# Expert loop of a two-layer backbone step: first pair's slot weights and mixed gate row made during its up products, offsets read ahead of the activation's wait

## The chip, the cores and the metric

The kernel runs on one core of a Trainium2 chip. The metric is device time in microseconds (us) of one execution, inputs and outputs in HBM. Below, PE is TensorE, DVE is VectorE, ACT is ScalarE, POOL is GpSimd and SP is the engine whose queue issues most transfers.

## The reference

One inference step of a two-layer backbone over 384 tokens of width 1024 (128 context tokens and 256 latent ones). Each layer has a mixer (GLA in layer 0, mLSTM in layer 1) and then a mixture of 32 experts, of which each token uses two. All is float32. What matters here is the expert part:

```python
comb = jnp.sum(jax.nn.one_hot(eid, N_EXPERTS, dtype=F32) * (gw[:, None] * top_p)[..., None], axis=1)
a = jnp.einsum("nd,edf->nef", hf, w_gate)
u = jnp.einsum("nd,edf->nef", hf, w_up)
hid = jax.nn.silu(a) * u * comb[..., None].astype(h.dtype)
return jnp.einsum("nef,efd->nd", hid, w_down).reshape(B, T, D)
```

Its result is multiplied by a gate row (one for context tokens, one for latent tokens), added to the scaled input and layer-normalised.

## The kernel before

**The pairs.** Routing sorts the tokens by expert, and `xg` holds the sorted token columns. Experts are taken two at a time: 16 pairs per layer, with 64 slots for each expert. A pair i goes through these steps, spread over the engines:

- DVE `bring_x(i)` reads the two experts' offsets from `offi` into registers (L2338, `value_load`), waits until the up products of the pair before are done (`gu_ready`), and copies two blocks of 64 token columns into `xs` (L2335).
- PE `up_first(i)` and `up_second(i)` make the gate and up products of both experts into bank 6 (16 products each, L1229); the second signals `gu_ready`. `up_first` waits for `xs`, for `ya_sb` (bank 6 emptied of the down products of an earlier pair) and for weights; `up_second` waits for its own weights.
- ACT `gate(i)` makes the activation (L1775, `sg_ready`), DVE `keep_hidden(i)` multiplies it with the up half (L2370, `hid_ready`), PE turns it (L1238), ACT `keep_hidden(i)` copies the turned block (L1779, `ht_sb`), and PE `down` makes two halves of 512 columns into banks 6 and 7 (L1246).
- DVE `pair_weights(i)` finds for each slot which token it holds and with which weight (L2422 to L2439, from `qrow`); its two sums tell how much of a slot is latent and how much context. ACT `mix_gates(i)` scales one gate row by the first sum (L1802); DVE `mix_context(i)` adds the other row times the second (L2382). DVE `keep_y(i)` multiplies the down products by this mixed row (L2375; the first half signals `ya_sb`).
- ACT `cut_rows`, DVE `cut_y` and PE `add_parts` split the result in two and add it to the tokens' sums through a one-hot product (L1789, L2405, L1253).

**What sets the order.** Each engine runs its own list in the order in which it is written, and semaphores join the lists. For pairs 2 to 14 of a layer the order stands in a hardware loop (`Fori`); pairs 0 and 1 and the last one are written out. PE does, for pair i: `up_first(i)`, turn of i-1, `up_second(i)`, adding of i-2, `down(i-1)`. For pair 1 nothing stands between `up_second(1)` and `up_first(2)` but two products that start sums (L1280), and between `down(0)` and `up_first(1)` nothing stands.

**Weights.** A pair needs six pieces of 1 MB. SP issues them in one queue (`bring`, L514): the first up halves of pair i when `up_first(i-1)` has read the ring, the second when `gu_ready` of i-1 comes, the down pieces when the down products of i-1 are done. Three pieces of pair 1 go to spare tiles early (L545, L548).

**Before the loop.** DVE makes the list of overfull experts (to L2449), then waits for the rows of the gate (`rows_in`, transfers issued by POOL at L614 and L615), and only then takes up `keep_hidden(0)`. `qrow` is complete when ACT signals `xg_ready` (L1768).

Of the kernel before, what the change touches and what calls it, by code (L numbers as in the profile page):

```python
# [43 lines left out]
NS = 2 * N  # L44
# [4 lines left out]
G = 2  # L49
# [116 lines left out]
def backbone_step(nc, A, O):  # L166
    ctx = ExitStack()
    with ctx:
        def sb(name, shape, dt=F32):
            return ctx.enter_context(nc.sbuf_tensor(name, shape, dt))  # L170
# [199 lines left out]
        offi = sb("offi", [1, NE], I32)  # L370
# [1116 lines left out]
        def _(act):  # L1487
# [185 lines left out]
            for l in range(DEPTH):  # L1673
                if l == 0:
# [12 lines left out]
                    for d in range(2):  # L1687
                        for h in range(H // 2):
                            i = d * H + h
# [83 lines left out]
                def gate(i):  # L1773
                    act.wait_ge(S["gu_ready"], i + (p0 + 1))
                    f(sg, bank[6][:, 0:DE], ACT.Silu).then_inc(S["sg_ready"], 1)  # L1775

                def keep_hidden(i, place=hidT):
                    act.wait_ge(S["ht_ready"], i + (p0 + 1))
                    f(place.rearrange("p a b -> p (a b)"), bank[7][:, 0:FE * P], ACT.Copy).then_inc(S["ht_sb"], 1)  # L1779

                def cut_rows(i):

                    first = isinstance(i, int) and i == 0
                    if not first:
                        act.wait_ge(S["comb_done"], i + p0)
                    for y in range(2):
                        c = slice(y * HALF, (y + 1) * HALF)
                        act.wait_ge(S[("ya_sb", "yb_sb")[y]], i + (p0 + 1))
                        f(hi[0][:, c], ysb[:, 1, c], ACT.Copy).then_inc(S["y_cut"], 1)  # L1789
# [8 lines left out]
                def mix_gates(i):  # L1798

                    act.wait_ge(S["cw_step"], i * 6 + 6 * (p0 + 1))  # L1800
                    last = isinstance(i, int) and i == NPAIR - 1
                    f(mixed[last], gate_row[:, 1, :], ACT.Copy, scale=wsum[last][0]).then_inc(S["gate_mix"], 1)  # L1802

                gate(0)
                keep_hidden(0)
                mix_gates(0)
                cut_rows(0)
                gate(1)
                mix_gates(1)
# [38 lines left out]
        def _(dve):  # L1848
            steps = [0]

            def own(ins):

                steps[0] += 1
                ins.then_inc(S["dve_step"], 1)
                dve.wait_ge(S["dve_step"], steps[0])
# [211 lines left out]
            for l in range(DEPTH):  # L2067
                if l == 0:
# [8 lines left out]
                    for d in range(2):  # L2077
                        for h in range(H // 2, H):
                            i = d * H + h
# [254 lines left out]
                def take(off, u):  # L2334
                    return dve.tensor_copy(xs[:, :, u * CAP:(u + 1) * CAP], xg[:, :, bass.ds(off, CAP)])  # L2335

                def bring_x(i):
                    off = [dve.value_load(offi[0:1, bass.ds(i * G + u, 1)], min_val=0, max_val=NS) for u in range(G)]  # L2338
                    if isinstance(i, int) and i < 2:
                        dve.wait_ge(S[("xg_first", "xg_ready")[i]], l + 1)  # L2340
                    if not (isinstance(i, int) and p0 + i == 0):
                        dve.wait_ge(S["gu_ready"], i + p0)
                    for u in range(G):
                        ins = take(off[u], u)
                    ins.then_inc(S["xs_ready"], 1)

                bring_x(0)
                if l == 0:
                    mod_columns(1, 2)

# [17 lines left out]
                def keep_hidden(i):  # L2368
                    dve.wait_ge(S["sg_ready"], i + (p0 + 1))
                    dve.tensor_tensor(hid, sg, bank[6][:, DE:2 * DE], ALU.mult).then_inc(S["hid_ready"], 1)  # L2370
# [15 lines left out]
                def keep_y(i):  # L2386
                    last_two = isinstance(i, int) and i == NPAIR - 2
                    mix_context(i)
                    if last_two:
                        pair_weights(NPAIR - 1)  # L2390
                    dve.wait_ge(S["ya_ready"], i + (p0 + 1))
                    gated(bank[6][:, :], 0).then_inc(S["ya_sb"], 1)
                    if last_two:
                        mix_context(NPAIR - 1)
                    dve.wait_ge(S["yb_ready"], i + (p0 + 1))
                    gated(bank[7][:, :], 1).then_inc(S["yb_sb"], 1)

                def cut_y(i):
                    if not (isinstance(i, int) and i == 0):
                        dve.wait_ge(S["comb_done"], i + p0)  # L2400
                    dve.tensor_scalar(onehot[0][:, :], cwp, 0.0, None, ALU.is_gt)
                    for y in range(2):
                        c = slice(y * HALF, (y + 1) * HALF)
                        dve.wait_ge(S["y_cut"], i * 2 + (2 * l * NPAIR + y + 1))
                        ins = dve.tensor_tensor(lo[0][:, c], ysb[:, 1, c], hi[0][:, c], ALU.subtract)  # L2405
                    ins.then_inc(S["cw_ready"], 1)
                    if not (isinstance(i, int) and i == NPAIR - 2):
                        pair_weights(i + 1)
# [12 lines left out]
                def weights(col, step, done, w=cwp):  # L2421
                    dve.tensor_copy(pcol[:, :], col).then_inc(step, 1)  # L2422
                    dve.wait_ge(step, done + 1)
                    dve.scalar_tensor_tensor(out=w, in0=qrow[:, 0, :], scalar=pcol[:, 0:1], in1=qrow[:, 2, :],
                                             op0=ALU.is_equal, op1=ALU.mult).then_inc(step, 1)
                    dve.scalar_tensor_tensor(out=ctmp, in0=qrow[:, 1, :], scalar=pcol[:, 0:1], in1=qrow[:, 3, :],
                                             op0=ALU.is_equal, op1=ALU.mult).then_inc(step, 1)
                    dve.wait_ge(step, done + 3)
                    return dve.tensor_tensor(w, w, ctmp, ALU.add)

                def pair_weights(i):

                    done = i * 6 + 6 * p0
                    last = isinstance(i, int) and i == NPAIR - 1
                    w = cwps[last]
                    weights(colq[:, bass.ds(i, 1)], S["cw_step"], done, w).then_inc(S["cw_step"], 1)
                    dve.wait_ge(S["cw_step"], done + 4)
                    dve.tensor_reduce(wsum[last][0], w[:, P:N], AX, ALU.add).then_inc(S["cw_step"], 1)
                    dve.tensor_reduce(wsum[last][1], w[:, 0:P], AX, ALU.add).then_inc(S["cw_step"], 1)  # L2439
                    if last:  # L2440
                        dve.tensor_scalar(onehot[1][:, :], w, 0.0, None, ALU.is_gt).then_inc(S["cw_ready"], 1)

                dve.wait_ge(S["list_row"], l + 1)
                own(dve.tensor_copy(xlist[:, 0:MAXL], bank[7][:, 0:MAXL]))
                own(dve.tensor_scalar(xlist[:, MAXL:2 * MAXL], bank[7][:, MAXL:2 * MAXL], float(NS), None, ALU.add))
# [4 lines left out]
                                             op0=ALU.mult, op1=ALU.add))  # L2450
                dve.sem_inc(S["lists"], 1)
                dve.wait_ge(S["rows_in"], 32 * (2 * l + 2))
                keep_hidden(0)
                bring_x(1)
                pair_weights(0)
                keep_y(0)
                cut_y(0)
                keep_hidden(1)
                bring_x(2)
                with dve.Fori(2, NPAIR - 1) as i:  # L2460
                    keep_hidden(i)
                    bring_x(i + 1)
                    keep_y(i - 1)
                    cut_y(i - 1)
                keep_hidden(NPAIR - 1)
# [8 lines left out]
                with dve.If(n_ext > 0):  # L2474
                    with dve.Fori(0, n_ext) as i:
                        off = dve.value_load(xlisti[0:1, bass.ds(i + MAXL, 1)], min_val=0, max_val=NS)
# [138 lines left out]
```

## Time and profile before

| | |
|---|---|
| median of 3 runs | 1139.62 us (1132.14 to 1140.8) |
| profiled execution | 1142.95 us, span 1141.2 us |
| PE | 1047.4 us busy, 92% |
| DVE | 515.7 us busy, 45% |
| ACT | 317.7 us busy, 28% |
| POOL | 97.3 us busy, 9% |
| transfers | 328.08 MB, mean 287 GB/s |
| mean granted TensorE clock | 0.971 |

Busy PE is not PE at its peak, and a share of the whole span hides that stages differ: the mixers keep PE busy with few bytes, the expert loops (some 325 to 580 us and 855 to 1110 us of the span) move most of the bytes. The difference between the profiled time and its span, 1.75 us, lies around the first and last instruction.

### The profile page before, as it was taken

Reading aid. Unit: us, or ns where it says so; the run is one execution under the profiler, and the core shown is the slowest. Engines: PE = TensorE matmul, PEld = TensorE weight load, DVE = VectorE, ACT = ScalarE, POOL = GpSimd, SP = SyncE. Lnnn points to the kernel's source line nnn. Section 1 sums busy time; section 2 is a strip of 40 time slices with the busy share of each in tenths; the row PEclk is TensorE's granted clock in tenths of the full one; section 3 lists DMA queues with packets and bytes.
Section 4 is the critical chain, followed back from the end, with each engine's and each line's share of the span. In section 5 each row is a group of like instructions: output and inputs, shape, how many; then the busy total and the mean of one; then the engine's idle time right before and its main releaser. Section 6 shows DMA issues by size and latency. Waiting matters only on the chain.

```text
span 1141.2 us, 13425 instructions
## 1 busy us (share of the span) xinstructions
PE 1047.4 (92%) x4516; PEld 501.1 (44%) x4516; DVE 515.7 (45%) x1188; ACT 317.7 (28%) x546; POOL 97.3 (9%) x169
## 2 busy tenths in 40 slices
PE   6999999999988999999969999999978999999995
PEld 3444534444543333333435656645553433333442
DVE  2374232336553554555674123212765345555455
ACT  1343321222431222222233334341252122221223
POOL 4000000013230000000031000000430000000000
PEclk9999999999899999999989999999969999999998
DMA  9994447493598999999852313213468899999973
GB/s 368 421 398 184 194 194 271 172 412 145 235 359 337 416 419 421 422 422 420 347 223 117 128 58 138 74 37 119 167 256 369 312 420 422 418 418 422 422 306 115
DMA packets 51305, 328.08 MB, mean 287 GB/s; under 512 B 6144, under 2 KB 8784, under 8 KB 14528
## 3 DMA queue, kind: packets, MB, share of 16 engines
q1 hardware_dynamic: 44672, 299.92, 65.3%
q0 software_dynamic: 4832, 20.68, 4.8%
q10 hardware_dynamic: 1760, 6.94, 1.6%
q8 instruction: 24, 0.39, 0.1%
q14 instruction: 17, 0.14, 0.0%
HBM read 320.64 MB, written 6.88 MB: 287 GB/s over the span
## 4 chain that ended last, share of the span: by engine, by line
PE 60%; DMA 28%; DVE 5%; issue 3%; ACT 2%; SPq 2%; POOL 0%; DVEq 0%; ACTq 0%; POOLq 0%
PE bank L768 34%; DMA ring<-in_w_moe 22%; PE bank L1229 13%; DMA ring<-in_w_mod 4%; PE bank L794 3%; PE bank L1246 2%; PE bank L1253 2%; DMA ring<-in_w_out 1%; SPq L514 1%; PE bank L1288 1%; DVE zT L1919 1%; DMA region<-h_store,toki 1%; PE bank L1206 1%; DVE lstat L1922 1%; PE bank L1297 1%
## 5 line engine op out<-in xcount | busy, mean ns | idle before, releaser
L1229 PE MATMUL bank<-ring,region 128*64 128x512 f32 x976 | 225.3, 595 | 25.9 <-DMA ring<-in_w_moe 23.2
L768 PE MATMUL bank<-ring,hT 128*128 128x512 f32 x336 | 148.1, 596 | 0.0
L1229 PEld LDWEIGHTS bank<-ring,region 128*64 128x64 f32 x976 | 73.3, 137 | 147.5 <-issue 146.4
L1246 PE MATMUL bank<-ring,region 128*64 128x512 f32 x512 | 116.5, 598 | 0.9 <-ACT region L1779 0.9
L768 PEld LDWEIGHTS bank<-ring,hT 128*128 128x128 f32 x336 | 63.0, 190 | 77.8 <-issue 76.7
L768 PE MATMUL bank<-ring,region 128*128 128x512 f32 x192 | 85.4, 597 | 4.9 <-ACT region L1737 1.6
L1789 ACT ACTIVATE hi<-region 128x512 fp32r<-128x512 f32 x60 | 37.7, 630 | 169.8 <-DVE region L2375 169.8
L768 PE MATMUL bank<-hT,ring 128*128 128x384 f32 x224 | 77.5, 499 | 1.2 <-DMA ring<-in_w_in 1.2
L2370 DVE TENSOR_TENSOR region<-region,bank 128x256 f32<-128x256 f32 x32 | 13.5, 421 | 139.9 <-ACT region L1775 139.9
L1253 PE MATMUL bank<-hi,onehot 128*128 128x512 f32 x180 | 73.9, 410 | 0.0
L1253 PE MATMUL bank<-lo,onehot 128*128 128x512 f32 x180 | 70.6, 392 | 0.0
L2375 DVE TENSOR_TENSOR region<-bank,region 128x512 f32<-128x512 f32 x60 | 41.3, 691 | 49.8 <-PE bank L1246 49.6
L1246 PEld LDWEIGHTS bank<-ring,region 128*64 128x64 f32 x512 | 34.2, 137 | 66.8 <-issue 65.1
L1802 ACT ACTIVATE region<-region 128x1024 f32<-128x1024 f32 x30 | 34.4, 1148 | 93.3 <-DVE region L2439 93.3
L768 PEld LDWEIGHTS bank<-ring,region 128*128 128x128 f32 x192 | 35.5, 190 | 47.5 <-issue 42.8
L768 PEld LDWEIGHTS bank<-hT,ring 128*128 128x128 f32 x224 | 42.4, 194 | 30.9 <-issue 5.9
L1527 ACT ACTIVATE region<-bank 128x512 f32<-128x512 f32 x24 | 14.3, 596 | 127.0 <-PE bank L768 127.0
L768 PE MATMUL bank<-region 64*128 64x256 f32 (+6 forms) x264 | 47.8, 398 | 0.8 <-DVEq L1885 0.4
L1253 PEld LDWEIGHTS bank<-hi,onehot 128*128 128x128 f32 x180 | 33.8, 188 | 30.8 <-issue 22.7
L2335 DVE COPY region<-region 128x512 f32 x67 | 25.8, 425 | 44.2 <-issue 37.7
L2382 DVE SCALAR_TENSOR_TENSOR region<-region 128x1024 f32<-128x1024 f32 x30 | 38.4, 1280 | 2.4 <-ACT region L1802 2.4
L2198 DVE TENSOR_TENSOR region<-region,bank 128x384 f32<-128x384 f32 x8 | 4.4, 554 | 77.3 <-PE bank L768 77.1
(355 smaller groups left out, 1288.9 us busy)
## 6 DMA issues: line engine op xcount, KB each, us to landing
ring<-in_w_moe SPq DMA_DIRECT2D x195, 1024.0 KB, 8.6
ring<-in_w_mod SPq DMA_DIRECT2D x42, 1024.0 KB, 11.1
ring<-in_w_in SPq DMA_DIRECT2D x21, 1024.0 KB, 8.1
region<-in_w_mod SPq DMA_DIRECT2D x5, 1024.0 KB, 13.8
ring<-in_w_out SPq DMA_DIRECT2D x4, 1024.0 KB, 7.3
ring<-in_w_out SPq DMA_DIRECT2D x8, 512.0 KB, 7.5
region<-gate_store POOLq DMA_DIRECT2D x4, 1024.0 KB, 7.7
region<-in_lnrows POOLq DMA_DIRECT2D x4, 1024.0 KB, 10.6
```

Of the source, the lines that this page charges most:

```text
L768: ins = pe.matmul(out, lhsT, rhs, start=start, stop=stop, skip_group_check=True)
L794: ins = pe.matmul(b[c * P // CT:(c + 1) * P // CT, :], scT[:, k, :], w[:, c, :], start=k == 0, stop=k == KD - 1, skip_group_check=True)
L1229: ins = pe.matmul(bank[6][u * CAP:(u + 1) * CAP, :], xs[:, k, u * CAP:(u + 1) * CAP], places[u][:, at:at + 2 * DE], start=k == 0, stop=k = ...
L1246: ins = pe.matmul(bank[6 + y][u * CAP:(u + 1) * CAP, :], turned[:, f, u * CAP:(u + 1) * CAP], w, start=f == 0, stop=f == FE - 1, skip_grou ...
L1253: return pe.matmul(bank[2 * t + y][:, :], onehot[last][:, t * P:(t + 1) * P], part[last][:, c], start=False, stop=False, skip_group_check= ...
L1527: ins = f(both[:, :, 0:DV], o[:, :].rearrange("p (a c) -> p a c", a=2), ACT.Copy)
L1789: f(hi[0][:, c], ysb[:, 1, c], ACT.Copy).then_inc(S["y_cut"], 1)
L1802: f(mixed[last], gate_row[:, 1, :], ACT.Copy, scale=wsum[last][0]).then_inc(S["gate_mix"], 1)
L2335: return dve.tensor_copy(xs[:, :, u * CAP:(u + 1) * CAP], xg[:, :, bass.ds(off, CAP)])
L2370: dve.tensor_tensor(hid, sg, bank[6][:, DE:2 * DE], ALU.mult).then_inc(S["hid_ready"], 1)
L2375: return dve.tensor_tensor(ysb[:, 1, c], b, mixed[last][:, c], ALU.mult)
L2382: dve.scalar_tensor_tensor(out=mixed[last], in0=gate_row[:, 0, :], scalar=wsum[last][1], in1=mixed[last], op0=ALU.mult, op1=ALU.add).then_ ...
```

## The change

`mix_gates(0)` moves on ACT from behind `keep_hidden(0)` to ahead of it. On DVE `pair_weights(0)` moves from behind `bring_x(1)` to ahead of `keep_hidden(0)`, with a wait for `xg_ready`, which `bring_x(1)` had (and still has). `bring_x` is cut in two: `places_of` reads the offsets, `bring_x` takes them. The reading now stands ahead of the wait for the list (pair 1) or ahead of `keep_hidden` (pairs 2 to 15, in the hardware loop too). Nothing is computed in another way.

```diff
                 gate(0)
+                mix_gates(0)
                 keep_hidden(0)
-                mix_gates(0)
                 cut_rows(0)
...
-                def bring_x(i):
-                    off = [dve.value_load(offi[0:1, bass.ds(i * G + u, 1)], min_val=0, max_val=NS) for u in range(G)]
+                def places_of(i):
+                    return [dve.value_load(offi[0:1, bass.ds(i * G + u, 1)], min_val=0, max_val=NS) for u in range(G)]
+
+                def bring_x(i, off):
...
-                bring_x(0)
+                bring_x(0, places_of(0))
...
+                off = places_of(1)
                 dve.wait_ge(S["list_row"], l + 1)
...
                 dve.wait_ge(S["rows_in"], 32 * (2 * l + 2))
+                dve.wait_ge(S["xg_ready"], l + 1)
+                pair_weights(0)
                 keep_hidden(0)
-                bring_x(1)
-                pair_weights(0)
+                bring_x(1, off)
                 keep_y(0)
                 cut_y(0)
+                off = places_of(2)
                 keep_hidden(1)
-                bring_x(2)
+                bring_x(2, off)
                 with dve.Fori(2, NPAIR - 1) as i:
+                    off = places_of(i + 1)
                     keep_hidden(i)
-                    bring_x(i + 1)
+                    bring_x(i + 1, off)
                     keep_y(i - 1)
                     cut_y(i - 1)
```

## Rows read from the trace of the kernel before

**Rows 1.** The page: bytes moved in 40 equal slices of the span, GB/s.

```profile
GB/s 368 421 398 184 194 194 271 172 412 145 235 359 337 416 419 421 422 422 420 347 223 117 128 58 138 74 37 119 167 256 369 312 420 422 418 418 422 422 306 115
```

**Rows 2.** Busy time by stretch: stretch, length, engines, then clock, DMA share, GB/s.

```profile
396.00:546.00 150.00, 140.96 (x626) 59.09 (x625) 76.22 (x151) 30.63 (x50) 0.00 (x0) 1.00 1.01 421
```

**Rows 3.** The chain that ended last, steady loop: start, length, what.

```profile
395.56 10.39 DMA ring<-in_w_moe
```

**Rows 4.** Waits, 396 to 546 us: who for whom, total us, times, longest.

```profile
PE bank L1229 <- DMA ring<-in_w_moe: 9.0, 10, 0.9
```

**Rows 5.** The chain that ended last, first pairs of both layers.

```profile
342.85 3.06 issue
...
357.65 3.66 PE bank L1229 x16
...
872.86 2.91 issue
875.77 8.80 PE bank L1229 x32
...
887.58 3.65 PE bank L1229 x16
```

**Rows 6.** Timeline of layer 0's pair 0 on DVE and ACT: start, length, what.

```profile
333.33 0.49 ACT L1766 ACTIVATE region<-bank 128x384 f32<-128x384 f32 x1 [0.15 <-PE bank L768]
...
334.47 0.17 DVE L2449 SCALAR_TENSOR_TENSOR colx<-bank,colx 128x11 f32<-128x11 f32 x1
...
337.26 0.38 ACT L1775 ACTIVATE region<-bank 128x256 f32<-128x256 f32 x1 [2.05 <-PE bank L1229]
337.75 0.42 DVE L2370 TENSOR_TENSOR region<-region,bank 128x256 f32<-128x256 f32 x1 [3.11 <-ACT region L1775]
...
338.76 0.38 ACT L1779 ACTIVATE region<-bank 128x256 f32<-128x256 f32 x1 [1.12 <-PE bank L1238]
...
340.03 0.15 DVE L2422 COPY pcol<-colq 128x1 f32<-128x1 f32 x1
...
342.63 1.15 ACT L1802 ACTIVATE region<-region 128x1024 f32<-128x1024 f32 x1 [3.48 <-DVE region L2439]
...
343.81 1.28 DVE L2382 SCALAR_TENSOR_TENSOR region<-region 128x1024 f32<-128x1024 f32 x1 [1.22 <-ACT region L1802]
```

**Rows 7.** Reads of offsets (ns min/median/max), and pair 2's copies behind them.

```profile
L2338 DVEq TENSOR_LOAD <-offi x12: 298/306/329, 337.8 to 411.0; - x12
...
356.54 0.76 DVE L2335 COPY region<-region 128x512 f32 x2 [0.96 <-issue]
```

**Rows 8.** Busy time by stretch, first pairs of both layers (columns as rows 2).

```profile
346.00:350.00 4.00, 4.00 (x12) 1.41 (x14) 3.90 (x9) 1.08 (x2) 0.68 (x3) 0.61 1.02 365
...
876.00:880.00 4.00, 4.00 (x12) 1.37 (x10) 3.90 (x10) 0.93 (x2) 0.00 (x0) 0.58 1.02 426
...
353.50:381.10 27.60, 26.57 (x115) 10.70 (x112) 9.22 (x19) 5.25 (x9) 0.00 (x0) 1.00 0.87 339
...
883.00:911.20 28.20, 27.09 (x117) 11.01 (x114) 9.24 (x20) 5.25 (x9) 0.00 (x0) 1.00 0.76 290
```

**Rows 9.** Weights: issue, and us to landing; the last was issued at 884.59.

```profile
337.25 0.33 SPq L514 DMA_DIRECT2D ring<-in_w_moe  x1
ring<-in_w_moe SPq DMA_DIRECT2D x1, 1024.0 KB, 10.6
...
867.26 0.33 SPq L514 DMA_DIRECT2D ring<-in_w_moe  x1
ring<-in_w_moe SPq DMA_DIRECT2D x1, 1024.0 KB, 8.3
...
ring<-in_w_moe SPq DMA_DIRECT2D x1, 1024.0 KB, 4.9
```

**Rows 10.** The later transfer behind rows_in in layer 0: issue, us to landing.

```profile
320.60 0.59 POOL L615 DMA_DIRECT2D region<-in_lnrows  x1
...
region<-in_lnrows POOLq DMA_DIRECT2D x1, 1024.0 KB, 10.5
```

## Prediction

> **What bounds the kernel now.** I read the page's slices first. In the stretches of the expert loops the bytes per second stand at about 420, and at the start of each loop (slices of 359, 337 and of 369, 312) they do not [rows 1]. So the loop has two regimes: a steady one and a start. In the steady one transfers move 421 GB/s with a DMA share of 1.01 [rows 2]; six pieces of 1.05 MB at that rate take 14.9 us a pair. The chain of waits agrees: each turn holds one long step of 10.39 us in which PE's product waits for weights [rows 3], and the waits show PE late for weights ten times in 150 us, 0.9 us each [rows 4]. PE could thus do a pair in some 14.0 us and gets its weights every 14.9. Whatever is made shorter on DVE, ACT or PE inside the steady loop only lengthens that 0.9 us.
>
> The start is different. There the chain shows PE standing still for 3.06 us in layer 0 and 2.91 us in layer 1 between `down(0)` and `up_first(1)` [rows 5]. The timeline says why [rows 6]: bank 6 has to be emptied, for which the mixed row is needed. `pair_weights(0)` runs from 340.03 until ACT's row can start at 342.63 (2.60 us); that row takes 1.15, DVE's 1.28, and only then comes the multiplication. All of it comes after `keep_hidden(0)` at 337.75, though DVE had been idle for 3.11 us before that. Behind the stall the next 32 products take 8.80 us in layer 1, and the same in layer 0; two halves at 3.66 are 7.32 [rows 5]. The clock column tells the rest: 0.61 and 0.58 of full speed in the four microseconds behind the stall, so part of the products ran at 1.2 GHz instead of 2.4 [rows 8].
>
> Since SP issues weights on signals from PE, a late PE leaves gaps in the weight stream. From 353.5 to 381.1 it moves 339 GB/s and from 883.0 to 911.2 only 290 [rows 8]. Against 421 that is 27.6 × (1 − 339/421) = 5.4 us idle in layer 0 and 28.2 × (1 − 290/421) = 8.8 us in layer 1. After these stretches the stream is full to the end of the loop. So an earlier start of the stream is carried to the end, up to these amounts and no further.
>
> **Pair weights and mixed row.** Nothing is added or removed, six DVE instructions and one of ACT move. DVE has finished its list at 334.64 and ACT the last copy into `qrow` at 333.82 [rows 6], and the rows of the gate landed at 320.60 + 10.5 = 331.1 [rows 10]. So `pair_weights(0)` can run from about 334.8 and, at its 2.60 us, ends at 337.4, ahead of the activation's end at 337.64 [rows 6]. `keep_hidden(0)` stays at 337.75; the margin is 0.3 us. On ACT the mixed row follows the activation: 337.66 to 338.81. The turned block was copied at 338.76 and now waits until 338.83: 0.07 us lost on the way to `down(0)`. DVE's row then ends at about 340.4, before the first down half is done near 341.1, and `ya_sb` comes near 341.9. PE ends `down(0)` at 342.92. The stall goes whole: 3.06 − 0.07 and 2.91 − 0.07.
>
> Without a stall I take the following 32 products at full clock: 8.80 − 7.32 = 1.48 us in each layer. Bounds: 0 if the clock falls anyway, 1.48.
>
> What is late next? `up_second(1)` needs the piece issued right after `gu_ready` of pair 0. In layer 1 it lands at 867.26 + 8.3 = 875.6 [rows 9], and PE wants it at 872.93 + 3.66 = 876.6: no wait. In layer 0 it lands at 337.25 + 10.6 = 347.9 and is wanted at 342.92 + 3.66 = 346.6: PE waits 1.3 us. The transfers in front of it are not moved by the change.
>
> **Offsets read ahead.** Two loads of some 0.31 us with their register work stand between `keep_hidden(1)` and the copies for pair 2; DVE is idle 0.96 us there [rows 7]. They move into the idle time before the activation. I keep 0.1 us for the dispatch of the copies: 0.86 us on the path from `gu_ready(1)` to `up_first(2)`, once per layer, as PE has nothing else to do there but two products that start sums. For pair 1 it is worth nothing once the stall is gone, as `xs` is ready at about 339.1, long before 342.9. In the hardware loop (13 turns a layer) it is worth nothing either: adding and `down` cover the copies on PE, and behind them stands the 0.9 us for weights [rows 4]. Were that cover gone, it would be 0.86 us a turn.
>
> A rule that speaks against this term: the Trainium skill, Advanced Engine Details and Errata, Sequencer Loop, says that engine instructions are pushed into a queue and wait for their semaphores there while the sequencer goes on. By that the loads would already run during the wait, and reading ahead would give 0. The row of this case is against it: the copies follow 0.96 us after `keep_hidden` [rows 7].
>
> **The sum.** Layer 1: 2.84 + 1.48 + 0.86 = 5.2 us earlier at `up_first(2)`. The idle 8.8 us of its stream is more, the next piece needs 4.9 us from issue to landing when nothing is ahead of it [rows 9], so issued near 880.2 it lands near 885.1, ahead of `up_second(2)` at 886: all 5.2 us count. Bounds: 3.7 with the clock at half, 4.3 without the offsets' term.
>
> Layer 0: 2.99 + 1.48 − 1.3 = 3.1 us at `gu_ready(1)`, 4.0 at `up_first(2)`. The weights of `up_second(2)`, issued 3.1 us earlier, then stand behind pieces still under way, which I estimate at 0.7 us of waiting; 3.2 us is left there. But the stream's gaps are what counts: every later burst is issued 3 us or more earlier, and the gaps, 5.4 us in several parts, close nearly all. PE catches up from its 0.9 us a turn. I take 4.7; bounds 3.2 and 5.4.
>
> Together 9.9 us. The profiled execution took 1142.95 us (span 1141.2), so 1133.05 by its own measure. It lies 3.3 us above the median of the runs shown; on the median 1139.62 that is **1129.7 us**, 0.87% less.
>
> **The rivals.**
> - *Weights hide it all.* If the stream's gaps came from the transfers themselves and not from late issues, nothing would reach the end: 1142.95, or 1139.6 on the median. For it: the loop runs at 421 GB/s for most of its length. Against it: the 0.87 and 0.76 DMA share behind the stall, when nothing but SP's waits could hold the stream back [rows 8]. Chance 0.12. The Trainium skill, Perfetto Trace Analysis, Identifying the Most-Contended Engine, says to improve the engine with the highest occupancy first; by that rule nothing is won here, since weights lead the loop. The same page, Optimization Strategy, adds that regimes differ, which is how I read the start of the loop [rows 8].
> - *Only the stall goes.* The clock still falls (PE waits 1.3 us in layer 0), or the offsets' loads already overlap. By the lower bounds this is 3.7 + 3.2 = 6.9 us: 1136.0, or 1132.7 on the median. Chance 0.17.
> - *The steady loop is shortened too*, if PE and not weights sets its pace: 13 turns × 0.86 × 2 = 22.4 us more, 1110.7, or 1107.3. Against it: PE waits for weights in every turn [rows 4]. Chance 0.04.
> - *Slower: the inverted queues.* `keep_hidden(0)` now stands behind `pair_weights(0)` on DVE, and the turned block behind the mixed row on ACT. If the weights started late, because the rows of the gate land late, PE's turn and `down(0)` would come late by the same amount. It decides when `pair_weights(0)` starts more than 0.3 us after 334.8; it eats layer 1's 5.2 us at a start of 5.5 us late, and with 14 us late in both layers it would cost some 27 − 10 = 17 us: 1160, or 1157. Against it: the rows land 3.6 us before they are needed [rows 6, 10]. Chance 0.03.
>
> **How the numbers follow.** The forecast has 0.64. The runs shown lie 8.7 us apart, so a time may fall by itself 7 us below its median. The range takes the forecast's bounds (6.9 to 10.7 us) and such a spread: 1139.62 − 10.7 − 7.5 = 1121.4 at the low end; above, the lower bounds on the profiled execution's own time, 1136.0, and 2 us of spread: 1138. Left out are most of the case without gain and the two far ones, about 0.2. One per cent (11.4 us) is about what a measurement can tell from no change. The forecast lies 1.5 us short of it: I give it 0.4 of its chance beyond, the shorter gain 0.1, the fast case all: 0.26 + 0.02 + 0.04 = 0.32. Slower by over 1%: the inverted queues and a little of the case without gain: 0.04. Within: 0.64.
>
> **What would show it.** In the profile after: the chain has no step of issue of about 3 us behind `down(0)`; the clock stays 1.00 there; L1802 of pair 0 starts right after L1775; the copies of pair 2 follow L2370 within 0.2 us; layer 0 shows a wait of about 1.3 us for weights before `up_second(1)`; the stretch behind it moves over 400 GB/s in layer 0 and some 350 in layer 1; the steady turn stays 14.9 us. Wrong would be: a full stream starting no earlier than before, a turn of another length, or `keep_hidden(0)` of pair 0 later than the activation.

## The result, and the profile after

The changed kernel takes 1136.34 us (median of 20 runs), the kernel before 1143.46 (also 20 runs, among them the three that stood ahead of the prediction, with their median of 1139.62). The medians lie 7.1 us apart. The ratio estimated from all these runs is 0.9944 with the 95% interval [0.9926, 0.9962]: 6.4 us are gained, between 4.3 and 8.5. The forecast was 1129.7. The direction came out, and so did the mechanism at the first pairs; what is left of it at the end of the loops did not. The profiled execution took 1138.25 us, its span 1136.5.

First the two stalls. This is the chain of waits of the changed kernel (start, length, what), layer 0 and then layer 1, where [rows 5] had an issue step of 3.06 and 2.91 us:

```profile
339.76 10.66 DMA ring<-in_w_moe
...
350.55 3.67 PE bank L1229 x16
...
354.23 6.71 DMA ring<-in_w_moe
...
361.08 3.65 PE bank L1229 x16
...
866.87 1.04 ACT region L1802
...
867.91 0.39 ACT region L1779
...
868.35 3.65 PE bank L1246 x16
872.01 6.87 PE bank L1229 x32
878.87 1.91 PE bank L1280 x4
880.79 0.07 issue
880.86 3.65 PE bank L1229 x16
```

In layer 1 `down(0)` (L1246) is followed at once by the 32 products of pair 1, and these take 6.87 us instead of 8.80. Then come the two products that start sums (L1280), and 0.07 us later `up_first(2)`. In layer 0 the chain does not run through `down(0)` at all: both `up_second(1)` (350.55) and `up_second(2)` (361.08) wait for a transfer. The waits of PE in layer 0, 336 to 365 us, say how much (engine, line, waited for: total us, times, longest):

```profile
PE bank L1229 <- DMA ring<-in_w_moe: 2.8, 2, 1.8
```

The timeline of DVE and ACT in layer 0 (start, length, what, idle time before and who ended it) shows the moved instructions:

```profile
337.37 0.15 DVE L2424 COPY pcol<-colq 128x1 f32<-128x1 f32 x1 [0.22 <-DVE colx L2452]
...
339.67 0.28 DVE L2441 TENSOR_REDUCE region<-region 128x1 f32<-128x128 f32 x1
340.18 0.42 DVE L2372 TENSOR_TENSOR region<-region,bank 128x256 f32<-128x256 f32 x1 [0.24 <-ACT region L1775]
340.52 0.75 DVE L2335 COPY region<-region 128x512 f32 x2
...
339.76 0.38 ACT L1775 ACTIVATE region<-bank 128x256 f32<-128x256 f32 x1 [2.05 <-PE bank L1229]
340.05 1.14 ACT L1802 ACTIVATE region<-region 128x1024 f32<-128x1024 f32 x1
...
354.66 0.42 DVE L2372 TENSOR_TENSOR region<-region,bank 128x256 f32<-128x256 f32 x1 [4.47 <-ACT region L1775]
354.99 0.76 DVE L2335 COPY region<-region 128x512 f32 x2
```

The weights of the slots are made from 337.37 to 339.95, just ahead of the activation's end; `keep_hidden(0)` at 340.18 waits for ACT alone. The mixed row starts directly behind the activation. For pair 2 the copies (354.99) follow `keep_hidden(1)` with no idle time marked, where [rows 7] had 0.96 us.

Last the stretches (start and end, length, busy time of PE, PEld, DVE, ACT and POOL, granted clock, DMA share, GB/s). The first two lie behind `down(0)` of layer 0 and of layer 1, where [rows 8] had its half-clock stretches. The next two answer to the stretches behind the stall, set earlier by as much as the loop runs earlier, the last two to [rows 2]:

```profile
346.00:350.00 4.00, 2.72 (x14) 0.69 (x10) 3.90 (x10) 0.63 (x1) 3.19 (x5) 1.00 1.02 422
872.00:876.00 4.00, 4.00 (x21) 1.29 (x18) 3.88 (x8) 0.63 (x1) 0.00 (x0) 1.00 1.01 418
...
351.90:379.50 27.60, 26.64 (x116) 10.45 (x113) 8.95 (x20) 5.25 (x9) 0.00 (x0) 1.00 0.97 392
876.30:904.50 28.20, 28.13 (x122) 11.24 (x119) 10.66 (x24) 5.25 (x9) 0.00 (x0) 1.00 0.88 339
...
396.00:546.00 150.00, 140.17 (x624) 58.52 (x622) 75.19 (x150) 30.65 (x50) 0.00 (x0) 1.00 1.01 422
926.00:1076.00 150.00, 139.02 (x612) 58.15 (x610) 73.53 (x147) 30.00 (x49) 0.00 (x0) 1.00 1.01 414
```

The clock is 1.00 in all of these stretches, which is the 2.4 GHz level. The weight stream behind the place of the stall is fuller (392 and 339 GB/s, before 339 and 290) but not full. The steady loop goes at 422 and 414 GB/s.

The two loops of all profiles, read at the start of PE's products (L1229), are the base for what follows. Times are us after the loop's first product, to the first product of `up_first(2)` (A) and to the first one of `up_second(5)` (B), where the stream is full in every kernel. C is the ten turns behind that, up to the first product of `up_second(15)`, which comes at B + C.

```
                   layer 0                        layer 1
kernel             A      B      C       B+C      A      B      C       B+C
before             32.40  80.83  149.07  229.90   32.32  80.90  149.48  230.38
r4_offsets_loop    32.41  80.75  149.36  230.10   32.32  80.73  149.20  229.94
r5_filler          32.95  81.37  149.17  230.54   32.99  80.56  149.21  229.77
after              28.34  76.53  149.58  226.11   26.38  74.50  151.96  226.46
r1_change          28.56  78.98  150.00  228.98   26.68  75.98  149.64  225.63
r10_change         27.01  77.33  150.11  227.43   26.38  74.74  150.14  224.88
r2_first_pair      29.45  78.28  149.14  227.42   27.62  77.41  149.48  226.89
r3_offsets_start   28.42  78.55  150.00  228.55   28.46  78.12  151.61  229.73
r8_late_small      26.58  76.25  149.58  225.83   26.38  75.62  150.81  226.43
r9_late_both       26.72  75.36  149.34  224.69   26.62  77.48  149.49  226.97
r12_late_both      26.30  76.37  150.24  226.61   26.38  74.90  149.02  223.92
r11_filler3        30.70  79.19  149.09  228.27   30.61  80.26  149.67  229.93
```

With the means of the change's three profiles (after, r1, r10) against the first two rows, 10.3 us are gained at A (4.4 in layer 0 and 5.8 in layer 1, rounded), 8.9 at B (3.2 and 5.7) and 7.0 at the end of the loops (2.5 and 4.5). The last number agrees with the timed runs. Outside the loops the executions differ by themselves: the stretch between the two loops takes 298.5 to 302.0 us in these twelve profiles, and the first loop starts 322.9 to 327.8 us into the span.

### The profile page after: what moved, and what is told of

It is laid out like the page before. It is cut to its first block, busy times and chain, and to the rows that moved or that the text cites. A ratio compares the mean times of both kernels' runs of the same rounds, so it can differ in the third digit from the quotient of the medians.

```text
span 1136.5 us, 13412 instructions
## 1 busy us (share of the span) xinstructions
PE 1046.6 (92%) x4516; PEld 501.5 (44%) x4516; DVE 512.9 (45%) x1188; ACT 317.4 (28%) x546; POOL 98.0 (9%) x169
## 4 chain that ended last, share of the span: by engine, by line
PE 60%; DMA 27%; DVE 6%; ACT 3%; issue 2%; SPq 1%; POOL 0%; ACTq 0%; DVEq 0%; POOLq 0%
PE bank L768 35%; DMA ring<-in_w_moe 23%; PE bank L1229 12%; PE bank L1246 3%; PE bank L1253 2%; PE bank L794 2%; DMA ring<-in_w_out 1%; DMA region<-h_store,toki 1%; SPq L514 1%; PE bank L1288 1%; DMA ring<-in_w_mod 1%; PE bank L810 1%; DVE lstat L1922 1%; DVE region L2047 1%; DVE region L2041 1%
## 5 line engine op out<-in xcount | busy, mean ns | idle before, releaser
L1229 PE MATMUL bank<-ring,region 128*64 128x512 f32 x976 | 225.5, 595 | 25.4 <-DMA ring<-in_w_moe 24.8
L1229 PEld LDWEIGHTS bank<-ring,region 128*64 128x64 f32 x976 | 73.8, 136 | 147.2 <-issue 146.1
L1246 PE MATMUL bank<-ring,region 128*64 128x512 f32 x512 | 116.5, 598 | 0.9 <-ACT region L1779 0.9
L1246 PEld LDWEIGHTS bank<-ring,region 128*64 128x64 f32 x512 | 34.2, 136 | 66.8 <-issue 65.2
L1527 ACT ACTIVATE region<-bank 128x512 f32<-128x512 f32 x24 | 14.3, 597 | 126.7 <-PE bank L768 126.7
L2407 DVE TENSOR_TENSOR lo<-region,hi 128x512 fp32r<-128x512 f32 x60 | 38.6, 684 | 0.0
```

The source lines that it names most:

```text
L1229: ins = pe.matmul(bank[6][u * CAP:(u + 1) * CAP, :], xs[:, k, u * CAP:(u + 1) * CAP], places[u][:, at:at + 2 * DE], start=k == 0, stop=k = ...
L1246: ins = pe.matmul(bank[6 + y][u * CAP:(u + 1) * CAP, :], turned[:, f, u * CAP:(u + 1) * CAP], w, start=f == 0, stop=f == FE - 1, skip_grou ...
L1527: ins = f(both[:, :, 0:DV], o[:, :].rearrange("p (a c) -> p a c", a=2), ACT.Copy)
```

## The experiments

My theory: the stall at bank 6 halves the clock behind it, both go with the first pair's part, the offsets are worth 0.86 us at pair 2 and nothing in the loop, and the start is carried to the end. Rivals: weights swallow the gain; reading ahead does nothing; the clock falls for another reason; the gain is lost behind the start.

### The two parts apart, and the loop's reading alone

`r1_change` is the changed kernel again. The other three each do one part:

```diff
 r2_first_pair: the change, without reading ahead
-                bring_x(1, off)
+                bring_x(1, places_of(1))
... (the same for pair 2 and in the loop)
 r3_offsets_start: the order of before, reading ahead for pairs 1 and 2
+                off = places_of(1)
                 dve.wait_ge(S["list_row"], l + 1)
...
+                off = places_of(2)
                 keep_hidden(1)
 r4_offsets_loop: the order of before, reading ahead in the loop
                 with dve.Fori(2, NPAIR - 1) as i:
+                    off = places_of(i + 1)
                     keep_hidden(i)
```

> The changed kernel itself, timed again beside the others. In its first profile PE was 4.1 us earlier at up_first(2) of layer 0 and 5.9 us earlier in layer 1, and 10.7 us in sum when the fifth pair's up products began; by the end of the loops 7.7 us were left. Theory A (the start's gain is whole, and what was lost behind it is the weight stream's own unevenness from run to run): 6 to 10 us faster than before, and this profile shows other losses in the steady turns than the first one. Theory B (a stream that starts earlier loses part of it again in the steady turns, in every run): about 6 us, and the steady turns of this profile again lose 2 to 4 us against 14.9 us a turn.

> Only the first pair's weights and mixed row are moved; the offsets are read where they were. The stall behind down(0) goes and the clock stays at full speed, but the 0.96 us before pair 2's copies stays. Theory A: about 8 us faster than before, 1.5 to 2 us less gain than the whole change. Theory C (reading offsets ahead in the hardware loop costs something in each turn): as fast as the whole change or faster, and shorter steady turns.

> Only the offsets of pairs 1 and 2 are read ahead; pair_weights(0) stays behind bring_x(1). pair_weights(0) then begins some 1 us earlier, so the stall is about 2.0 us in place of 3.0 in both layers, and pair 2 comes 0.96 us earlier on top. If the clock still falls: 1.9 us a layer, some 4 us in all. If the shorter stall keeps the clock at full speed: 3.8 us in layer 1 and somewhat less in layer 0, some 7 us in all.

> Only the hardware loop's offsets (pairs 3 to 15 of a layer) are read ahead. Theories A and B: no change in time (within 2 us), turns of 14.9 us, PE waiting longer or as long for weights. Theory C: slower, 0.1 us a turn or more (some 3 us). The rival of the prediction that PE sets the loop's pace: some 20 us faster.

Measured on one chip against 1143.72 us for the kernel before: the change 1135.92, ratio 0.9926 [0.9899, 0.9953]; the first pair alone 1135.07, 0.9936 [0.9912, 0.996]; the offsets at the start alone 1138.2, 0.9947 [0.9925, 0.997]; the loop's offsets alone 1143.74, 1.0006 [0.9981, 1.0031].

The loop's reading ahead is worth nothing that these runs show, and its ten turns stay at 149.4 and 149.2 us: DVE's part of a turn is covered. The two parts of the start are each worth most of the whole, so they overlap. The chain of layer 1 shows why, first with the first pair's part alone (r2_first_pair), around the reads of the offsets:

```profile
866.46 7.09 PE bank L1229 x32
873.55 0.02 issue
873.58 0.39 ACT region L1775
...
874.00 0.32 DVE region L2372
...
874.35 0.19 DVEq L2338
...
875.71 0.43 DVE region L2335
876.14 0.42 issue
876.56 3.65 PE bank L1229 x16
```

From the end of the 32 products to pair 2's first one it is 876.56 − 873.55 = 3.01 us; with the reading ahead it was 880.86 − 878.88 = 1.98, nearly all of it L1280. So the offsets' term is 1.0 us, and behind it the products that start sums are what is late next. The reads (DVEq, L2338) do not run while DVE waits for the activation: the first starts when the multiplication does, at 874.0. The Trainium skill, Advanced Engine Details and Errata, Sequencer Loop, has the sequencer go on while instructions wait in their queue. The 1.0 us here is against its holding for these reads.

And with the offsets alone (r3_offsets_start, the same place):

```profile
871.71 3.65 PE bank L1246 x16
875.36 1.80 issue
877.16 7.09 PE bank L1229 x32
884.25 1.92 PE bank L1280 x4
886.16 0.06 issue
886.22 3.65 PE bank L1229 x16
```

Reading ahead for pair 1 takes the reads off DVE's way to the mixed row, so the stall falls to 1.80 us, and behind a stall of 1.80 us the products run at full clock (7.09). The stall gives 1.1 us, the clock 1.7 and pair 2's offsets 1.0, which is 3.8 of the 3.9 us that A gained. Its profile was an execution 7 us over its own median, so its later columns say little.

### The stall filled with other products

If PE's standing still is what halves the clock, products in the stall keep it, though everything that the stall waits for stays as late. Six products without use, two instructions each, stand between `down(0)` and `up_first(1)`:

```diff
+                pe.wait_ge(S["pj_free"], n_pj[0])
+                for k in range(6):
+                    pe.matmul(bank[0][:, :], alpha_i[:, :], xtok[:, 0, 0:HALF], start=True, stop=True, skip_group_check=True)
                 (before up_first(1); r11_filler3 has range(3))
```

> The kernel before, with six products of 512 columns into a free bank put between down(0) and up_first(1) of each layer. They fill the time in which PE stands still and compute nothing that is used; the wait for the mixed row stays. If the half clock behind the stall comes from PE standing still, the clock stays at full speed there and the 32 products take 6.9 us and not 8.8: up_first(2) 1.9 us earlier in both layers, some 3 us less in all after what the stream gives back. If the clock falls for another reason, nothing changes.

> The kernel before with three filler products in place of six: six took 5.35 us where I had reckoned 2.6, longer than the stall of 3.0 us, so up_first(1) came 1.4 to 2 us late and what the clock gave back was lost again. Three should take 2.7 us and end just before the mixed row is ready. If PE's standing still is what halves the clock, the 32 products take 6.9 to 7.1 us, up_first(2) comes at 30.5 to 31 us after the loop's start (32.4 before) in both layers, and the time falls by some 2 us. If the clock falls all the same, 32.4 stays.

The chains, layer 0 of r5_filler and then of r11_filler3:

```profile
341.94 5.35 PE bank L1364 x12
347.29 7.04 PE bank L1229 x32
```

```profile
341.05 2.77 PE bank L1364 x6
343.82 0.30 issue
344.12 7.10 PE bank L1229 x32
```

Six fillers took 5.35 us, twice what I had reckoned, so they overran the stall and the time stayed: 1143.08 against 1143.04, ratio 1.0009 [0.9978, 1.0041]. The 32 products behind them show the mechanism all the same, 7.04 us in place of 8.80. With three, `up_first(1)` starts as late as before (2.77 + 0.30 us behind `down(0)`) and the products take 7.10: A comes 1.7 us earlier in both layers by the clock alone. At B 1.6 and 0.6 us are left; the time, 1139.54 against 1141.98, ratio 0.9983 [0.9956, 1.0011], is too small to tell from nothing. So the halved clock follows from PE's standing still, and is worth 1.7 us a layer at A.

### Fewer bytes in the loop

Does the steady stream hide the gain? Both kernels were run with half of each down piece of pairs 2 to 14 left out (the down products then use old columns):

```diff
-                    down_weights(i - 1)
+                    down_weights(i - 1, HALF * 2)
```

> The kernel before, with the down weights of pairs 2 to 14 loaded in half width only (5 MB a pair in place of 6; the down products then use old weights in the other half). The stream needs 12.4 us a pair, so PE is the bound with turns of about 13.9 us: 10 turns in 139 us, and some 20 us less than before over both layers.

> The changed kernel with the same halved down weights. With the stream out of the way what the start gains on PE should be kept to the end: 3.0 us in layer 0 (where up_second(2) still waits for weights) and 5.8 us in layer 1, 9 us less than the light kernel before, with little scatter. If reading offsets ahead in the hardware loop were worth anything when PE sets the pace, the turns would be shorter than 13.9 us as well, up to 1 us each.

Measured against 1143.04 us: 1127.13, 0.9852 [0.9798, 0.9906], and 1120.65, 0.9797 [0.9746, 0.9848]. The medians lie 6.5 us apart, about as much as with all bytes, but each is of four runs and the intervals overlap. The test is weaker than I meant it to be: the turns fell only to 14.3 to 14.6 us, and PE still waited for weights, as the stretch 396 to 546 of r7_light_after and its waits show:

```profile
396.00:546.00 150.00, 143.83 (x638) 59.55 (x636) 76.08 (x152) 31.25 (x51) 0.00 (x0) 1.00 0.96 359
...
PE bank L1229 <- DMA ring<-in_w_moe: 6.0, 8, 1.2
```

The halved pieces brought the rate down to 359 GB/s. A loop that PE alone sets was not reached, so this does not say what the change would be worth there.

### Layer 0's late weights

In layer 0 the weights of `up_second(1)` are late. What stands in the stream ahead of them? POOL's four small loads for the next mixer's gate (L730) and SP's load of a state (L562) are not needed until later. Each was moved behind the start:

```diff
 r8_late_small, on top of the change
+                    pool.wait_ge(S["comb_done"], NPAIR - 2)
                     for y in range(4):
                         pool.dma_start(wgt[:, :, 32 * y:32 * y + H], A["wgt"][y]).then_inc(S["gate_weights"], 16)
 r9_late_both, also (from behind bring(2, 1, 1) to behind the extra experts)
+                if l == 0:
+                    sp.dma_start(st0[:, :, :], A["st_ml"]).then_inc(S["state_in"], 16)
```

> The changed kernel, with POOL's four small loads of layer 0 (16 KB each, the mLSTM gate weights) held until near the end of the loop. In the profiles they pull the stream down to 230 to 300 GB/s while the weights of up_second(1) are under way. If they make those weights late, the wait of 0.3 to 1.4 us before up_second(1) in layer 0 goes, up_first(2) comes at 26.4 to 27 us after the loop's start as in layer 1 (28.3 to 28.6 with the change), and the time is some 2 us less than the change's. If the weights are late for another reason, layer 0 stays as it is.

> As the run with late small loads, and the 1 MB of layer 1's initial state moves from pair 2 of layer 0's loop to behind that loop in SP's queue. If layer 0 is held by the stream from pair 2 on, as I read it, this takes 2.5 us of stream away: the fifth pair's up products begin at 74.5 to 76 us as in layer 1 (76.5 and 79.0 with the change), 3 to 4 us less than the change and 10 to 12 us less than the kernel before. If PE holds layer 0 there, the time stays that of the run with late small loads.

> The changed kernel once more, to be compared with the two others of this call: 6 to 9 us less than before. If the stream gives back something in the steady turns in every run, the ten steady turns of a layer take 149.5 to 152 us here again, against 149.1 to 149.5 in the profiles of kernels that start as before.

> The kernel with the late small loads and the late state once more, to see whether its gain holds: 8 to 11 us less than before, up_second(5) of layer 0 at 74.5 to 76 us after the loop's start. The ten steady turns: 149.1 to 149.5 us a layer if only chance made them longer in the changed kernel's profiles, 149.6 or more if an earlier start gives something back each time.

On one chip, against 1140.38 us: late_small 1133.91, 0.993 [0.9901, 0.9959]; late_both 1132.42, 0.9919 [0.9892, 0.9946]; the change alone 1135.16, 0.9945 [0.9921, 0.997]. On another, against 1141.98: late_both 1132.72, 0.9925 [0.9898, 0.9951].

PE's wait for weights in layer 0, 336 to 365 us, falls from 2.8 us in the profile after (2.7 and 1.4 in the change's other two) to this in r8_late_small:

```profile
PE bank L1229 <- DMA ring<-in_w_moe: 0.3, 1, 0.3
```

In r9_late_both there is none, and layer 0's chain has the shape that layer 1 has:

```profile
339.72 3.65 PE bank L1246 x16
343.38 6.87 PE bank L1229 x32
350.25 1.91 PE bank L1280 x4
352.16 3.65 PE bank L1229 x16
```

A comes at 26.3 to 26.7 us in layer 0, as in layer 1. So most of the wait for weights goes with POOL's small loads. At the end of layer 0's loop the two late_both profiles are 1.9 us ahead of the change's three on the mean. r8_late_small, with the small loads alone, ends there at 225.83, within 0.2 us of that mean, so moving the state is not shown to add anything. late_both has the lowest times of the kernels that load every weight: some 2.7 us under the change on the same chip, though the intervals of the two overlap.

## Why the prediction was wrong in size and right in kind

**The stall** was to go but for 0.07 us: it went (chain), in both layers, and the turned block was not even late (867.91 − 866.48 = 1.43 us behind the activation's start, before 1.50).

**The clock** was put at 1.48 us a layer. The cause is shown by the fillers; the size was low: 32 products take 6.87 to 7.10 us, not 7.32, as only a first half behind a pause takes 3.65 and one that follows another takes 3.43. The term is 1.7 to 1.9 us.

**The offsets** were put at 0.86 us at pair 2 and measured 1.0; nothing in the hardware loop, as forecast (r4). That rejects the rival of a shorter steady loop.

**What is late next in layer 0:** 1.3 + 0.7 us of waiting for weights forecast, 2.8, 2.7 and 1.4 measured. At A the sum was 4.0 and 5.2 us and the profiles give 4.4 and 5.8. Up to here the sum held, and was rather low.

**The step that failed: carrying the start to the end.** For layer 0 I took 4.7 us on the ground that every burst is issued 3 us earlier and the stream's gaps "close nearly all"; for layer 1 that all 5.2 us count. At B layer 0 has 3.2 us, its own lower bound, and layer 1 5.7; at the loops' ends 2.5 and 4.5 are left: 7.0 and not 9.9 us. The timed gain of 6.4 says the same (8.5 and 6.3 in the two repeats of the change). The forecast of over 400 GB/s behind layer 0's start was missed too: 392, 382 and 387 in the three profiles, so that of 5.4 us idle about 27.6 × (1 − 387/421) = 2.2 stay and 3.2 are closed. The gaps do not come from late issue alone. From r1_change, layer 0 (us after the loop's start, read from the issue and the semaphore of each transfer; all are 1 MB):

```
transfer                       issue   landing   behind the one before
state (L562)                   27.1    36.3      2.9
pair 3, first up, expert 1     32.4    38.8      2.5
pair 3, first up, expert 2     33.0    41.7      2.9
pair 3, second up, expert 1    37.4    44.8      3.1
pair 3, second up, expert 2    37.9    47.3      2.5
pair 2, down, expert 1         44.0    51.5      4.3
pair 2, down, expert 2         44.5    54.0      2.5
```

In a full stream pieces land 2.5 us apart. The first down piece of pair 2 was issued 3.3 us before the piece ahead of it had landed, and still landed 4.3 us behind it: 1.8 us are lost there. At the same place it is 2.7 to 4.8 us, on the mean 4.0, in the eighteen loops of the kernels with an earlier start, and 2.5 to 4.2, on the mean 3.3, in the six of the kernels with the old one (before, r4, r5). So an issue during the transfer of the piece ahead does not always close the gap, and my estimate counted any overlap as a closed gap. How early is early enough these traces do not say: issued 3.2 us before the landing ahead, this piece landed 2.5 us behind it in layer 1 of r5_filler and 4.8 in layer 0 of r12_late_both. Why the overlap isn't enough was not tested.

**A second loss, whose cause stays open,** is in the steady turns. The ten turns took 149.07 to 149.48 us in the six loops of the three kernels with the old start, and 149.02 to 151.96 in the eighteen with an earlier one. That is 0.5 us a loop in layer 0 and 0.9 in layer 1 on the mean, but r2, r9, the second loop of r12 and the first of r11 show next to none. The traces say at which piece it is lost. In the ten turns the first down piece of a pair is the one issued latest, 4.3 us before the landing of the piece ahead (median; the other five kinds 5.6 us or more). With an earlier start it lands over 2.6 us behind that piece 27 times in 180, with the old one 3 times in 60; of the other pieces 4 in 900 and none in 300 do. These late first down pieces cost 0.76 us a loop with an earlier start and 0.11 with the old one, nearly the whole difference. It is the kind of piece that is late in the start too. Why it is late more often behind an earlier start stays open.

In the profile after there is one other long turn, in its chain of layer 1:

```profile
933.38 11.77 DMA ring<-in_w_moe
...
949.69 10.34 DMA ring<-in_w_moe
```

The first is 1.4 us longer than the usual one of [rows 3]. The transfers from 936.5 to 939 us hold a fetch of code (queue, kind: packets, MB, share of 16 engines):

```profile
q8 instruction: 1, 0.02, 2.6%
```

In the kernels with the old start such a fetch falls 36 to 60 us behind the loop's start, here 83. A piece lands 1.4 us late beside it here, and 1.3 and 1.5 us late beside one ahead of the ten turns in layer 1 of r3 and of r2, so it may have cost this one turn; that was not tested. As a cause of the loss in general other traces speak against it: layer 1 of r3 took 151.61 us for its ten turns with the fetch at 70 us, ahead of them, and layer 0 of r3, with a fetch at 87 us, has the next two pieces 2.5 us apart.

**A second step that failed: the base of the number.** The sum was made against an execution of 1142.95 us and gave 1133.05. I then moved it onto the median of the three runs shown, 1139.62, as though the profiled execution were 3.3 us too long. It was the three runs that were low: over 20 the median is 1143.46. Of the 6.6 us between 1129.7 and 1136.34, 3.3 are this step and 3.3 the terms above. The measured time lies within the range, and the gain is under 1%, the case that had the largest chance.

**The rivals.** *Weights hide it all* falls: the interval of the ratio excludes 1. The Trainium skill, Perfetto Trace Analysis, Identifying the Most-Contended Engine, would have the engine with the highest occupancy improved first. The trace agrees for the steady turns (r4, nothing) and not for the start, where work on DVE at 45% and ACT at 28% gave 6.4 us. "Only the stall goes", 6.9 us, comes near to the gain by its size, but not by its steps, as the clock and the offsets' term are both there at A. The inverted queues did not decide: `keep_hidden(0)` kept 0.2 us of margin.

## What to carry to other kernels

Work that an engine does behind a wait and that does not need it belongs ahead of it, above all where the next engine stands still behind it; price the stall, then the clock behind it, and look at which products come after. Such a gain, won in front of a stage that transfers bound, is kept only as far as the stream gets fuller, so read when each piece lands behind the one before, and not only when it is issued. And hold a sum against the execution it was read from; three runs are no reason to move it.

## What the runs showed of the hardware that was not expected

- A stall of 1.80 us (layer 1) or 1.83 (layer 0) left the 32 products behind it at full clock, 7.09 and 7.10 us (r3); behind one of 2.91 or 3.06 us they took 8.80 (before).
- Six products of 128x512, of an operand that makes two instructions of each, took 5.35 us, 0.45 us an instruction; three took 2.77.
- The stream in the steady stretches (396 to 546 and 926 to 1076 us) moves 420 to 422 GB/s in the six of the kernels with the old start (before, r4, r5), and 412 to 422, on the mean 417, in the sixteen of the change and its variants (after, r1, r2, r3, r8, r9, r10, r12). The late first down pieces told above, 0.65 us in 149, are by an estimate half of it; the rest is open.
